# Reading the mixing weights from their own matrices in wide tiles, without a copy of them by pieces

**Profile.** One profiled execution on the slowest core, in us unless ns is written; L12 is line 12 of the kernel. 1 busy time (PEld: TensorE's weight loads), 2 busy tenths in 40 slices (PEclk: granted clock), 3 DMA queues, 4 the chain that ended last, 5 costly groups with the idle time before them and its releaser, 6 DMA issues.

```text
span 3112.7 us, 28252 instructions
## 1 busy us (share of the span) xinstructions
PE 1799.7 (58%) x9056; PEld 912.4 (29%) x9056; DVE 1962.5 (63%) x5205; ACT 409.8 (13%) x1104; POOL 1971.8 (63%) x2119
## 2 busy tenths in 40 slices
PE   6873766674566667556667644555555544544335
PEld 4642333342243334223334311222222211221001
DVE  1128766665667766576666656677777777777542
ACT  1012111111211111120111110101101111110001
POOL 0025666666766676676666666777677777776775
PEclk9996878876788888678888765666677667666667
DMA  9978999999999999999999999999999999999998
GB/s 344 311 255 315 412 413 411 412 412 410 410 409 407 413 412 393 414 413 413 413 390 413 413 332 402 403 402 413 375 397 394 413 397 408 401 399 378 413 413 343
DMA packets 370069, 1220.86 MB, mean 392 GB/s; under 512 B 39921, under 2 KB 74001, under 8 KB 369922
## 3 DMA queue, kind: packets, MB, share of 16 engines
q0 software_dynamic: 298336, 1083.65, 87.8%
q1 hardware_dynamic: 66546, 132.50, 11.7%
q10 hardware_dynamic: 5040, 2.90, 0.4%
HBM read 1195.46 MB, written 23.44 MB: 392 GB/s over the span
## 4 chain that ended last, share of the span: by engine, by line
DMA 33%; DVE 20%; POOL 20%; issue 10%; PE 9%; ACT 1%; POOLq 0%; ACTq 0%; DVEq 0%
DMA v_all<-in_expert_v_dram,v_idx 14%; DMA wide<-in_expert_u_dram,u_idx 11%; POOL v_all L1288 10%; DMA u_rows<-in_expert_u_dram,u_idx 7%; POOL wide L1276 7%; PE ps_y L2008 6%; POOL u_rows L1276 3%; DVE wide L1723 3%; DVE u_rows L1723 2%; PE ps_a L1950 2%; DVE pick L1676 1%; DVE pick L1682 1%; DVE pick_f L1687 1%; DVE top_i L1641 1%; DVE top_i L1648 1%
## 5 line engine op out<-in xcount | busy, mean ns | idle before, releaser
L2008 PE MATMUL ps_y<-v_all,spread 128*32 128x512 f32 x4032 | 815.6, 952 | 1101.1 <-DMA v_all<-in_expert_v_dram,v_idx 1089.4
L1288 POOL DMA_INDIRECT v_all<-in_expert_v_dram,v_idx x1008 | 951.9, 944 | 453.5 <-issue 276.7
L1723 DVE CUSTOM_DVE_ANT_0 wide<-wide,ps_x 128x1024 f32<-128x1024 f32 x684 | 823.6, 1219 | 583.0 <-DMA wide<-in_expert_u_dram,u_idx 552.6
L1276 POOL DMA_INDIRECT wide<-in_expert_u_dram,u_idx x684 | 646.6, 945 | 307.7 <-issue 170.4
L2008 PEld LDWEIGHTS ps_y<-v_all,spread 128*32 128x32 f32 x4032 | 161.1, 147 | 1528.0 <-issue 1508.3
L1723 DVE CUSTOM_DVE_ANT_0 u_rows<-u_rows,ps_x 128x1024 f32<-128x1024 f32 x340 | 410.7, 1219 | 266.0 <-DMA u_rows<-in_expert_u_dram,u_idx 253.1
L1276 POOL DMA_INDIRECT u_rows<-in_expert_u_dram,u_idx x340 | 322.0, 947 | 158.3 <-issue 82.1
L1950 PE MATMUL ps_a<-wide,h2T 128*128 128x256 f32 x1024 | 267.3, 419 | 9.9 <-ACT h2T L1391 5.4
L1950 PEld LDWEIGHTS ps_a<-wide,h2T 128*128 128x128 f32 x1024 | 210.7, 212 | 114.1 <-issue 73.0
L1824 PE MATMUL ps_m<-hT,w_ring 128*128 128x256 f32 x768 | 190.1, 403 | 0.0
L1824 PEld LDWEIGHTS ps_m<-hT,w_ring 128*128 128x128 f32 x768 | 151.1, 203 | 85.6 <-issue 65.6
(11 more groups left out here) (314 smaller groups left out, 1845.3 us busy)
## 6 DMA issues: line engine op xcount, KB each, us to landing
w_ring<-w_pieces SPq DMA_DIRECT2D x84, 512.0 KB, 6.8
v_all<-in_w_ada_dram SPq DMA_DIRECT2D x24, 1024.0 KB, 9.2
v_all<-in_expert_v_dram,v_idx POOLq DMA_INDIRECT x1008, 8.8
wide<-in_expert_u_dram,u_idx POOLq DMA_INDIRECT x684, 8.8
wide<-in_w_in_dram SPq DMA_DIRECT2D x5, 2048.0 KB, 21.1
w_pieces<-wide SPq DMA_DIRECT2D x20, 512.0 KB, 9.4
out_rows<-in_x_prompt_dram SPq DMA_DIRECT2D x13, 512.0 KB, 7.2
wide<-in_w_q_dram SPq DMA_DIRECT2D x1, 6144.0 KB, 22.7
```

Of the source, the lines that this page charges most:

```text
L1276: pool.indirect_dma_start(u_rows[g % URING][:, :], None, t["expert_u"][0], bass.IndirectOffsetOnAxis(ap=idx, axis=0)).then_inc(u_landed[g ...
L1288: pool.indirect_dma_start(home[:, :], None, t["expert_v"][0], bass.IndirectOffsetOnAxis(ap=idx, axis=0)).then_inc(landed, 16)
L1723: dve.tensor_tensor_reduce(rows[:, :], rows[:, :], x, 1.0, 0.0, ALU.mult, ALU.add, acc).then_inc(done, 1)
L2008: last = pe.matmul(ps_y[32 * j:32 * j + 32, c * HALF:(c + 1) * HALF], spread[n % 2][:, 32 * m:32 * m + 32], homes[j][0][:, c * HALF:(c + 1 ...
```

**Starting point.**

| stretch of the span, us | PE busy | DVE busy | POOL busy | PE clock granted | DMA share | GB/s |
|---|---|---|---|---|---|---|
| 50 to 100 | 46.90 | 10.51 | 0.00 | 0.98 | 1.00 | 345 |
| 100 to 150 | 39.54 | 10.48 | 0.00 | 0.90 | 0.99 | 310 |
| 150 to 200 | 49.37 | 8.60 | 11.63 | 0.99 | 0.85 | 301 |
| 250 to 275 | 6.78 | 24.36 | 11.87 | 0.70 | 0.76 | 276 |
| 800 to 1500 | 446.06 | 459.38 | 471.13 | 0.79 | 1.02 | 409 |
| 2400 to 3000 | 282.18 | 416.86 | 429.21 | 0.67 | 1.01 | 402 |

**Reference program.**

```python
def layer(x, c, conv_prefix, ...):
    sh1, sc1, gt1, sh2, sc2, gt2 = ada_params(c, w_ada, b_ada)      # silu(c) @ w_ada + b_ada
    h = rms_norm(x, g_pre_mix) * (1 + sc1) + sh1
    p = jnp.einsum('bld,de->ble', h, w_in)
    b_gate, c_gate, hc, u, v = jnp.split(p, ...)                    # 512 columns each
    yc, conv_state = short_conv_mixer(b_gate, c_gate, hc, conv_prefix, conv_w)   # b * conv3(c * h)
    ys, v_rows = chunk_sgu(u, v, sgu_norm_g, w_s, b_s)              # u * (tril(w_s) @ norm(v) + b_s)
    mix = jnp.einsum('ble,ed->bld', jnp.concatenate([yc, ys], axis=-1), w_out)
    x = x + gt1 * rms_norm(mix, g_post_mix)
    h2 = rms_norm(x, g_pre_ffn) * (1 + sc2) + sh2
    x = x + gt2 * rms_norm(peer_ffn(h2, ...), g_post_ffn)
    return x, conv_state, v_rows

def peer_block(xb, w_q, sub_keys, expert_u, expert_v):              # 128 rows, 8 heads, 16 experts each
    ...
    act = jax.nn.gelu(jnp.einsum('tkd,td->tk', expert_u[expert], xb))
    return jnp.einsum('tk,tkd->td', g * act, expert_v[expert])
```

**Change tried.** The copy and all that waits for it are gone. The passes read `w_in` and `w_out` from the inputs themselves, in 84 tiles of 512 rows by 256 columns (again 512 KB), so that a run of bytes in HBM is 1 KB where it was 4 KB in the copy. Two neighbouring pieces of 128 columns now share one PSUM bank: four small products with zeros open the bank, the first tile adds rows 0 to 511 of both pieces, the second tile the rest. ScalarE and VectorE then handle two pieces with one instruction where they can. In the first part, the output rows of the samples come ahead of those of the prompt. The conv state is turned by TensorE and stored in rows, not in single elements.

```diff
@@ -52,10 +52,8 @@
 
 PASS = 2 * P
 PASSES = SEQ // PASS
-CHUNKS_IN = IN_DIM // P
-ORDER = ([("v", 0), ("v", 1), ("c", 0), ("h", 0), ("b", 0), ("v", 2), ("v", 3), ("u", 0), ("u", 1),
-          ("c", 1), ("h", 1), ("b", 1), ("u", 2), ("u", 3), ("c", 2), ("h", 2), ("b", 2), ("c", 3), ("h", 3), ("b", 3)]
-         + [("o", d) for d in range(KD)])
+PAIRS = [("v", 0), ("c", 0), ("h", 0), ("b", 0), ("v", 1), ("u", 0), ("c", 1), ("h", 1), ("b", 1), ("u", 1),
+         ("o", 0), ("o", 1), ("o", 2), ("o", 3)]
 EVERY_PASS = ("xstd_done", "v_dev_done", "c_done", "c_copied", "h_done", "z_done", "b_done", "conv_done", "mixed_done",
               "mixed_kept", "u_done", "gated_done", "ostd_done", "x1_done", "x1std_done")
 FIRST_COL = {"b": 0, "c": CONV, "h": 2 * CONV, "u": 3 * CONV, "v": 4 * CONV, "o": 0}
...
@@ -290,17 +282,6 @@
...
-
-            def store_piece(n):
-                kind, i = ORDER[n]
-                col = FIRST_COL[kind] + i * P
-                if kind != "o":
-                    sp.wait_ge(win_landed[kind], 16)
-                    sp.dma_start(scratch["w"][n], w_in[:, :, col:col + P]).then_inc(held["win_stored"], 16)
-                else:
-                    sp.wait_ge(wout_landed[0], 16)
-                    sp.wait_ge(wout_landed[1], 16)
-                    sp.dma_start(scratch["w"][n], w_out[:, :, col:col + P]).then_inc(held["wout_stored"], 16)
 
...
@@ -316,25 +297,19 @@
...
-            for n in range(2 * SLOTS, PAIRS):
+            for n in range(2 * SLOTS, FEEDS):
                 load_ada(n)
-                store_piece(n - 2 * SLOTS)
                 if n == 2 * SLOTS + 4:
                     sp.dma_start(w_out[:, 0:KD // 2, :], t["w_out"][0][0:D // 2, :].rearrange("(k p) n -> p k n", p=P)
-                                 ).then_inc(wout_landed[0], 16)
-            sp.wait_ge(ada_done, PAIRS)
+                                 ).then_inc(wout_landed, 16)
+            sp.wait_ge(ada_done, FEEDS)
             sp.dma_start(w_out[:, KD // 2:KD, :], t["w_out"][0][D // 2:D, :].rearrange("(k p) n -> p k n", p=P)
-                         ).then_inc(wout_landed[1], 16)
-            for n in range(PAIRS - 2 * SLOTS, CHUNKS_IN):
-                store_piece(n)
+                         ).then_inc(wout_landed, 16)
             sp.wait_ge(b_done, CB)
             sp.wait_ge(projected, 5)
-            sp.wait_ge(held["win_stored"], 16 * CHUNKS_IN)
             for part, cols in enumerate((slice(0, 2 * QCOLS), slice(2 * QCOLS, HEADS * QCOLS))):
                 sp.dma_start(w_q[:, :, cols], t["w_q"][0][:, cols].rearrange("(k p) n -> p k n", p=P)
                              ).then_inc(held["wq_landed"][part], 16)
-            for n in range(CHUNKS_IN, len(ORDER)):
-                store_piece(n)
             sp.wait_ge(stored, 16 * QUADS * 5)
...
@@ -486,16 +460,16 @@
...
+            act.wait_ge(summed, 1)
+            root(ps_o, s_x1, 1)
+            act.wait_ge(row_step, SAMPLE_X1)
+            root(s_x1[:, :, :], s_h2, 2)
             act.wait_ge(o_done, 1)
...
@@ -936,12 +906,13 @@
...
-        w_ring = [sb(f"w_ring{i}", [P, KD, P]) for i in range(2)]
-        v_dev = sb("v_dev", [P, 2, 2, P])
+        w_ring = [sb(f"w_ring{i}", [P, KD // 2, 2 * P]) for i in range(2)]
+        dev_z = sb("dev_z", [P, 2 * (2 + PASS)])
+        v_dev = dev_z[:, 0:2 * PASS].rearrange("p (g b c) -> p g b c", g=2, b=2)
         v_norm = sb("v_norm", [P, 2, 2, P])
-        sq = [v_dev[:, i, :, :].rearrange("p b c -> p (b c)") for i in range(2)]
-        c_sb = sb("c_sb", [P, PASS])
-        z = sb("z", [P, 2 + PASS])
+        sq = [v.rearrange("p g b c -> p (g b c)") for v in (v_dev[:, :, :, :], v_norm[:, :, :, :])]
+        c_sb = sb("c_sb", [P, 2, PASS])
+        z = dev_z[:, :].rearrange("p (i n) -> p i n", i=2)
...
@@ -1176,10 +1146,12 @@
...
 
-            def load_piece(n):
-                if n == CHUNKS_IN:
-                    sp.wait_ge(wout_stored, 16 * KD)
-                sp.dma_start(w_ring[n % 2][:, :, :], scratch["w"][n % PIECES]).then_inc(w_landed[n % 2], 16)
+            def load_tile(n):
+                kind, i = PAIRS[n % TILES_W // 2]
+                rows, cols = slice(n % 2 * (D // 2), (n % 2 + 1) * (D // 2)), slice(FIRST_COL[kind] + 2 * i * P,
+                                                                                  FIRST_COL[kind] + 2 * (i + 1) * P)
+                src = t["w_out" if kind == "o" else "w_in"][0][rows, cols]
+                sp.dma_start(w_ring[n % 2][:, :, :], src.rearrange("(k p) n -> p k n", p=P)).then_inc(w_landed[n % 2], 16)
 
             def step(n, p, s):
                 q = p - 1
@@ -1205,16 +1177,19 @@
...
+                            done, already, each = done_of[unit[0]]
+                            if unit[2]:
+                                sp.wait_ge(done, already + each * q + unit[1] + 1)
+                            else:
+                                sp.wait_ge(w_used, n // 2 + 1)
+                            load_tile(n + 2)
+
+            load_tile(0)
+            load_tile(1)
             store_x1(0, 1)
 
             for n in range(ROUNDS - 1):
...
@@ -1290,12 +1265,11 @@
...
                         if n == 0 and i == 0:
-                            pool.wait_ge(win_stored, 16 * CHUNKS_IN)
                             pool.wait_ge(u_half_ready, n + 1)
                         if i == (TOPK if n == 0 else 0):
                             pool.wait_ge(u_idx_ready, n + 1)
...
@@ -1811,29 +1805,41 @@
...
         def _(pe):
-            def weights(kind, i, k):
-                return w_ring[ORDER.index((kind, i)) % 2][:, k, :]
-
-            def piece_landed(p, kind, i):
-                n = (p - 1) * PIECES + ORDER.index((kind, i))
-                pe.wait_ge(w_landed[n % 2], 16 * (n // 2) + 16)
-
-            def project(p, kind, i, rhs):
-                piece_landed(p, kind, i)
-                for k in range(KD):
-                    last = pe.matmul(place(kind, i), weights(kind, i, k), rhs[:, k, :], start=(k == 0), stop=(k == KD - 1))
+            def landed(p, kind, i, half):
+                n = (p - 1) * TILES_W + 2 * PAIRS.index((kind, i)) + half
+                pe.wait_ge(w_landed[half], 16 * (n // 2) + 16)
+
+            def opened(kind, i):
+
+                for c in range(4):
+                    last = pe.matmul(pair_place(kind, i)[:, c * P:(c + 1) * P], zeros[:, :], zeros[:, :], start=True, stop=False,
+                                     skip_group_check=True)
                 return last
 
-            def square_sums(p, d):
-                pe.wait_ge(o_kept, KD * (p - 1) + d + 1)
-                for j in range(2):
-                    last = pe.matmul(ps_ssq[:, j, d:d + 1], sq[d % 2][:, j * P:(j + 1) * P], one[:, 0:1],
-                                     start=True, stop=True)
+            def project(p, kind, i, half, rhs):
+                landed(p, kind, i, half)
+                if half == 0:
+                    opened(kind, i)
...
@@ -1575,40 +1559,50 @@
...
-                        dve.wait_ge(c_copied, 4 * p + i + 1)
-                        dve.tensor_tensor(z[:, 2:2 + PASS], c_sb[:, :], place("h", i), ALU.mult).then_inc(z_done, 1)
-                        dve.wait_ge(z_done, 4 * p + i + 1)
-                        do(dve.tensor_scalar(c_sb[:, :], z[:, 0:PASS], conv_w[:, i, 0:1], None, ALU.mult))
+                        do(dve.tensor_copy(z[:, :, 0:2], tail[:, 2 * i:2 * i + 2, :]))
+                        dve.wait_ge(h_done, 4 + 2 * q + i + 1)
+                        dve.wait_ge(c_copied, 4 + 2 * q + i + 1)
+                        dve.tensor_tensor(z[:, :, 2:2 + PASS], c_sb[:, :, :], both_of(pair_place("h", i)), ALU.mult
+                                          ).then_inc(z_done, 1)
+                        dve.wait_ge(z_done, 4 + 2 * q + i + 1)
+                        for part in range(2):
+                            own_mix.did(dve.tensor_scalar(c_sb[:, part, :], z[:, part, 0:PASS],
+                                                          conv_w[:, 2 * i + part, 0:1], None, ALU.mult))
                         for k in (1, 2):
-                            do(dve.scalar_tensor_tensor(out=c_sb[:, :], in0=z[:, k:k + PASS], scalar=conv_w[:, i, k:k + 1],
-                                                        in1=c_sb[:, :], op0=ALU.mult, op1=ALU.add))
-                        do(dve.tensor_copy(tail[:, i, :], z[:, PASS:PASS + 2]))
+                            for part in range(2):
+                                own_mix.settle(back=1)
+                                own_mix.did(dve.scalar_tensor_tensor(
+                                    out=c_sb[:, part, :], in0=z[:, part, k:k + PASS], scalar=conv_w[:, 2 * i + part, k:k + 1],
+                                    in1=c_sb[:, part, :], op0=ALU.mult, op1=ALU.add))
+                        do(dve.tensor_copy(tail[:, 2 * i:2 * i + 2, :], z[:, :, PASS:PASS + 2]))
                     elif kind == "b":
-                        dve.wait_ge(b_done, 4 * p + i + 1)
```

(166 more changed lines are left out.)

158 lines of the change are left out of this document (67 added, 91 removed), and 4 rows, old and new, of the table AT.

**Estimate beforehand.** The prediction took the DMA engines to bound the kernel from about 300 us to the end. Its sum was 3117 - 18 + 12 = 3111 us, with a range of 3088 to 3138 us.

**Outcome.** New time over old: 0.9915, so faster.

The changed kernel takes 3087.41 us (median of 4 runs, 3085.08 to 3088.75) against 3116.09 us for the kernel before in the same runs: 28.7 us less, a ratio of 0.9915 with a 95% interval of 0.9901 to 0.9929. The predicted way was right; the time lies 0.6 us under the low end of the predicted range, 3088 us, and the kernel before itself took 1 us less in these runs than in those the forecast started from.

What follows compares the result with a forecast made beforehand.

Steps and rivals of the forecast that it cites:

- 16 for the copy: Ahead of the DMA-bound stretch: about 8 us from SyncE's hold by w_out stores plus 8 us of TensorE's w_ada waits.
- 2 for state and shorter instruction lists: Perhaps 2 us more gained from the conv state stored in rows and from fewer VectorE instructions.
- 12 of cost: Inside the DMA-bound stretch: 32,256 more packets from loads in 1 KB runs, at 6 ns each, cost 12 us.
- the stretch of the gathers: From about 300 us to the end: DMA engines bound, share 1.01 to 1.02; earlier starts and DMA time count in full.
- The stores of the `w_out` pieces: Before the second part: eight stores hold SyncE from 177.6 to 208.1 us; removing them gives about 8 us.
- ScalarE's wait of 8.8 us: At the second part's start ScalarE waits for GpSimd's first constant; read as support for the gain of about 8 us.
- TensorE's waits for `w_ada`: From 100 us on TensorE waits 11.9 us for loads sharing full engines with the stores; 8 us counted as gain.
- The state stored in rows: Conv state stored in rows, not single elements: with fewer VectorE instructions, perhaps 2 us gained.
- The short runs: 84 loads of 512 KB in 1 KB runs, 43,008 packets instead of 10,752: 12 us at 6 ns, 28 at 14 ns.
- The bound of 14 ns: Highest price per short packet, from SyncE's queue's excess of 480 engine-us put wholly on 34,080 packets; 28 us in all.
- The opening products with zeros and the new steps: Extra products with zeros and the new order of units claimed to stay in idle time of TensorE, adding nothing.

**Why the prediction had the right side and a size that was far too small.**

The main cause of the 28.7 us is twofold, and each half was shown by putting it back alone into the changed kernel: with the whole copy of the weights stored again, but read by nobody, the kernel took 3107.6 us, and with the conv state stored again in single elements 3108.6 us, against 3087.4 us. Each is worth about 20 us. The reads of the weights in runs of 1 KB take 17 us back: with tiles of the same size read from contiguous bytes, in runs of 4 KB, the kernel took 3070.3 us. So dropping the copy and reading short runs in its place nearly cancel (20 against 17 us), and most of the net gain comes from the store of the state, which the change brings along only by the way. The forecast was 3111 us, a gain of 6 us, from 16 for the copy, 2 for state and shorter instruction lists, and 12 of cost. That the time still came out at the edge of the range is in part luck: the gains were undersized by some 23 us, and the undersized cost of the reads hid 5 us of that.

- **That the stretch of the gathers is bound by the DMA engines, so that time before it and DMA time within it count in full: right.** The lead of the changed kernel, taken at one instruction that comes once in each round, was 24.4 us in round 0 and was carried on; with runs of 4 KB it stayed at 25 to 28 us through the first 18 rounds. One reading under it was loose: TensorE is busy for two thirds only up to 1500 us; from 2400 to 3000 us it is 47%, which leaves the argument as it is.
- **The stores of the `w_out` pieces hold SyncE for 30.6 us, worth about 8 us: right in size, and only in company.** With these stores alone put back the kernel took 3088.5 us, 1 us more, because the load of `w_q` ahead of them goes out at 152 us without the `w_in` stores, and the hold then ends at 185 us, when TensorE ends as well. With both halves put back, `w_q` goes out at 176 us, SyncE is held until 207.5 us, and the second part begins at 208.2 us instead of 201.2 with the `w_in` half alone. The row that was read for it, ScalarE's wait of 8.8 us, was the wrong one: the wait is 8.4 us in the changed kernel too. What counted was which engine left the first part last.
- **TensorE's waits for `w_ada`, counted as 8 us: this step was undersized by half.** With the `w_in` stores alone put back, TensorE ended the first part at 200.9 us, without them at 184.8 us, 16 us apart. TensorE's waits for `w_ada` differ by 9 us (13.1 against 3.7 us from 60 to 160 us), and its idle time up to these ends by 9.7 us. The other 6.4 us are slower products: TensorE runs the same products in the same order and is busy 161.5 us instead of 155.1. With the longer waits the granted clock from 100 us to the last product with `w_ada` was 0.88 of the higher level (2.4 GHz); without the stores it was 1.00. The forecast counted the waits and nothing for the clock.
- **The state stored in rows, thrown into "perhaps 2 us": this step failed most.** Four stores of 1 KB each in 4-byte elements cost 21 us when put back alone (16 us in the trace of the kernel before, by the length of their round). While they ran there, the DMA share was 1.06 and the rate 177 GB/s over 20 us; put back into the changed kernel, they made their round 105.0 us long instead of 84.3. The time does not stand with the elements' own queue, whose share stayed at 10.6%: the gathers' packets took about 290 engine-us more, 18 us on 16 engines. The loss was to be seen in the page of before: one slice of 77.8 us shows 332 GB/s between slices of 413 and 402, and 81 GB/s less for 77.8 us is 6.3 MB, or 15 us at 412 GB/s. A slice that stands out in a stretch that is otherwise flat should have been asked what it is. The Trainium skill, "DMA: Bandwidth & Descriptors", section "Rules for kernel authors", says that a non-contiguous last dimension becomes one descriptor per element and should be rearranged, and its "Specifications" put the smallest transfer at line rate at 512 B; the trace agrees: 1,072 more packets in SyncE's queue for 1,024 elements, and 21 us for 4 KB.
- **The short runs, counted as 12 us with 28 at most: right in kind, undersized by a third.** They cost 17.1 us. The price taken was 6 ns a packet; measured it is 8.7 ns (280 engine-us over 32,256 packets), with the stride between the runs changed along with their length. The bound of 14 ns, from the excess of SyncE's queue, held. The Trainium skill, "DMA: Bandwidth & Descriptors", section "Why small descriptors are slow (HBM only)", gives about 3 cycles per packet beside one cycle for every 32 B; an estimate from it is 4 x 35 against 131 cycles for 4 KB, 7% of the 107 us that 44 MB take at 411 GB/s, about 7 us. The measurement is more than twice that and decides.
- **The opening products with zeros and the new steps stay in idle time: borne out by the runs.** The kernel with runs of 4 KB has all of them, and its lead is 27.0 us in round 0 and 26.9 us in round 17.

The three terms by the times of the runs, 20.2 + 21.2 - 17.1 = 24.3 us, leave 4.4 of the 28.7 us. Single runs of the kernel before spread by up to 13 us, and the lead of the changed kernel grows by 3.6 us from round 18 to the end. In the four other kernels without the element stores it grows there by 3.3 to 5.1 us, with the element stores put back by 0.8 us. So this growth may belong to the store as well; one trace of each kernel does not show it, and the cause stays open.

**What to carry to other kernels.**

When the DMA engines bound a stretch, count packets as well as bytes: a copy that makes later reads long costs once, the short reads cost on every pass. Here the short reads could be priced from their queue's share of the engines (8.7 ns for each packet more); the store in single elements could not, as its cost stood in the gathers' queue and showed only as a slice with a low rate. Such a store is not small at a few kilobytes: it slowed everybody's transfers while it ran, so turn it on an idle engine first. And before a price is put on a copy's issue time, look which engine leaves a stage last: the same hold of SyncE cost 1 us where TensorE ended as late, and 5.7 us where it ended earlier.

**What was not expected of the hardware.**

- 1,024 elements of 4 bytes, 4 KB in all, cost 21 us of a stretch at 402 to 415 GB/s; the DMA engines look fully busy (shares of 0.97 to 1.06) at 176 to 242 GB/s meanwhile, and the lost time stands in the gathers' queue, not in the elements' own.
- A load of 512 KB in runs of 1 KB lands 10.5 us after its issue, in runs of 4 KB after 6.8 us, among the same gathers; each packet that the runs of 1 KB add costs the engines 8.7 ns.
- Issuing eight stores of 512 KB in 512-byte runs held SyncE for 30 to 32 us behind the load of `w_q` in every kernel that had them (30.59, 31.68 and 30.31 us). In the first and the last of the three it set the end of the first part.
